# Split feed-forward weights kept in a scratch and read back by three of four blocks

## What was changed

Two scratches in HBM hold both halves of every split chunk. A slot's two halves are one tile now, so both move in one transfer of 1 MB. Block 0 loads and splits as before, and stores each split chunk; each slot's next load waits for that store. Blocks 1 to 3 load both halves from the scratch and wait for the store of the chunk; the splits on ScalarE, VectorE and GpSimd are left out there, and TensorE waits for the transfer. The diff, without the places that only pass the new names on:

```diff
@@ -102,6 +102,8 @@
     kT_d = nc.dram_tensor("kT_scratch", [2, SBW, TOK], F32R).ap()
     kcT_d = nc.dram_tensor("kcT_scratch", [2, SBW, PAST], F32R).ap()
     mixT_d = nc.dram_tensor("mixT_scratch", [2, D, TOK], F32R).ap()
+    gu_d = nc.dram_tensor("gate_up_scratch", [2 * FC, P, 2, D], F32R).ap()
+    dw_d = nc.dram_tensor("down_scratch", [FC, P, 2, D], F32R).ap()
     vp_d = nc.dram_tensor("v_scratch", [HEADS, PT, P, 2 * HD], F32R).ap()
     vs_d = nc.dram_tensor("v_sample_scratch", [HEADS, DEC, 2 * HD], F32R).ap()
     vc_d = nc.dram_tensor("v_cache_scratch", [HEADS, CT, P, 2 * HD], F32R).ap()
...
@@ -197,10 +199,19 @@
         assert size % 32 == 0
         return lo, nc.alloc_sbuf_tensor_at(n + "_raw", [P, *dims], F32, offset=nc.sbuf_base - size)
 
-    gw = [[sb(ctx, f"gw_hi{u}", [P, KD, P], F32R), *twice(f"gw_lo{u}", (KD, P))] for u in range(4)]
+    def split(n, dims):
+        both = sb(ctx, n, [P, 2, *dims], F32R)
+        size = 4
+        for x in dims:
+            size *= x
+        assert size % 32 == 0
+        raw = nc.alloc_sbuf_tensor_at(n + "_raw", [P, *dims], F32, offset=nc.sbuf_base - size)
+        return [both[:, 0], both[:, 1], raw, both]
+
+    gw = [split(f"gw{u}", (KD, P)) for u in range(4)]
     gw3_from = nc.sbuf_base - 8 * KD * P
     dw_from = nc.sbuf_base
-    dw = [[sb(ctx, f"dw_hi{u}", [P, D], F32R), *twice(f"dw_lo{u}", (D,))] for u in range(2)]
+    dw = [split(f"dw{u}", (D,)) for u in range(2)]
     hT = [[sb(ctx, f"hT_hi{u}", [P, XW], F32R), *twice(f"hT_lo{u}", (XW,))] for u in range(2)]
 
 
@@ -416,6 +427,8 @@
 
     g_loaded = [sem(f"g_loaded{u}") for u in range(4)]
     d_loaded = [sem(f"d_loaded{u}") for u in range(2)]
+    g_stored = [sem(f"g_stored{u}") for u in range(4)]
+    d_stored = [sem(f"d_stored{u}") for u in range(2)]
     g_hi, g_lo, u_lo, d_hi, d_lo = (sem(n) for n in ("g_hi", "g_lo", "u_lo", "d_hi", "d_lo"))
     gate_up, sig, silu, prod, h_hi, h_lo, down, summed = (
         sem(f"f_{n}") for n in ("gate_up", "sig", "silu", "prod", "h_hi", "h_lo", "down", "sum"))
@@ -562,6 +575,8 @@
         return bank[(GU_BANK if n == 0 else Z_BANK) + g]
 
     d_before = [2 * PAIRS * sum(tiles_of(a) for a in range(b)) for b in range(BLOCKS + 1)]
+
+    PER = 4 * PAIRS
 
     def downs_done(b, p):
 
@@ -743,6 +758,13 @@
                     sp.wait_ge(nat_stored, nat_stored_before(8 * BLOCKS))
                     sp.wait_ge(tails_stored, 128)
                     sp.wait_ge(vc_stored, 16 * CT)
+                if 4 <= L < PER + 4:
+                    sp.wait_ge(g_stored[L % 4], 16 * (L // 4))
+                if L >= PER:
+                    sp.wait_ge(g_stored[L % 4], 16 * (L % PER // 4 + 1))
+                    sp.dma_start(r32(gw[L % 4][3][:].rearrange("p j k f -> p (j k f)")),
+                                 r32(gu_d[L % PER].rearrange("p j x -> p (j x)"))).then_inc(g_loaded[L % 4], 16)
+                    return
                 sp.dma_start(gw[L % 4][2][:], (w_gate, w_up)[g].rearrange("(k p) f -> p k f", p=P)
                              [:, :, f * P:(f + 1) * P]).then_inc(g_loaded[L % 4], 16)
 
@@ -755,7 +777,26 @@
                     all_stored(BLOCKS - 1)
                 for e in range(2):
                     f = 2 * p + e
+                    if b == 0 and p or b == 1 and p == 0:
+                        sp.wait_ge(d_stored[e], 16 * (p or PAIRS))
+                    if b:
+                        sp.wait_ge(d_stored[e], 16 * (p + 1))
+                        sp.dma_start(r32(dw[e][3][:].rearrange("p j x -> p (j x)")),
+                                     r32(dw_d[f].rearrange("p j x -> p (j x)"))).then_inc(d_loaded[e], 16)
+                        continue
                     sp.dma_start(dw[e][2][:], w_down[f * P:(f + 1) * P, :]).then_inc(d_loaded[e], 16)
+
+            def store_gate(L):
+
+                sp.wait_ge((g_lo, u_lo)[L % 2], L // 2 + 1)
+                sp.dma_start(r32(gu_d[L].rearrange("p j x -> p (j x)")),
+                             r32(gw[L % 4][3][:].rearrange("p j k f -> p (j k f)"))).then_inc(g_stored[L % 4], 16)
+
+            def store_down(p):
+                for e in range(2):
+                    sp.wait_ge(d_lo, 2 * p + e + 1)
+                    sp.dma_start(r32(dw_d[2 * p + e].rearrange("p j x -> p (j x)")),
+                                 r32(dw[e][3][:].rearrange("p j x -> p (j x)"))).then_inc(d_stored[e], 16)
 
             def store_y(b, t):
                 sp.wait_ge(shifted, ln_tiles[ln_index(2, b)] + t + 1)
@@ -899,6 +940,7 @@
             for S in range(FP, FP + 2):
                 projection_stores(S)
             load_gate(2)
+            store_gate(0)
             for b in range(BLOCKS):
                 for p in range(PAIRS):
                     pair = PAIRS * b + p
@@ -908,12 +950,20 @@
                             load_gate(4 * pair + 3)
                         if i == 0 and p == 0 and b:
                             load_parameters(2, b - 1)
+                        if i == 1 and p and b == 0:
+                            store_down(p - 1)
+                        if i == 3 and b == 0:
+                            store_gate(4 * p + 1)
                         background(next(slot))
                     if more:
                         load_gate(4 * pair + 4)
                     if p:
                         for d in range(2 * tiles_of(b)):
+                            if d == 2 and b == 0:
+                                store_gate(4 * p + 2)
                             background(next(slot))
+                    elif b == 0:
+                        store_gate(4 * p + 2)
                     for i in range(4):
                         if i == 0:
                             load_down(b, p)
@@ -923,13 +973,19 @@
                     for i in range(4):
                         if i == 0 and more:
                             load_gate(4 * pair + 5)
+                        if i == 2 and b == 0:
+                            store_gate(4 * p + 3)
                         background(next(slot))
                     for i in range(4):
                         if i == 0 and more:
                             load_gate(4 * pair + 6)
+                        if i == 1 and b == 0 and p < PAIRS - 1:
+                            store_gate(4 * p + 4)
                         if p == 1 and b:
                             store_y(b - 1, i)
                         background(next(slot))
+                if b == 0:
+                    store_down(PAIRS - 1)
                 if b < BLOCKS - 1:
                     for d in range(2 * BT):
                         background(next(slot))
@@ -942,6 +998,10 @@
                 sp.dma_start(ys[:, cols], acc_s[SAMPLE_ROWS, cols]).then_inc(y_stored, 16)
             sp.wait_ge(y_stored, 16 * (BT * BLOCKS + 2))
             sp.wait_ge(o_stored, 16 * o_issues[-1])
+            for u in range(4):
+                sp.wait_ge(g_stored[u], 16 * PAIRS)
+            for e in range(2):
+                sp.wait_ge(d_stored[e], 16 * PAIRS)
 
         @block.tensor
         def _(pe):
...
@@ -1176,7 +1236,10 @@
                 pair = PAIRS * b + p
                 L = 4 * pair + 2 * e + g
                 if i == 0:
-                    pe.wait_ge((g_lo, u_lo)[g], L // 2 + 1)
+                    if b:
+                        pe.wait_ge(g_loaded[L % 4], 16 * (L // 4 + 1))
+                    else:
+                        pe.wait_ge((g_lo, u_lo)[g], L // 2 + 1)
                     if g == 0 and pair + e:
                         pe.wait_ge(silu, 2 * pair + e)
                     if g == 1 and pair + e:
@@ -1201,7 +1264,11 @@
                 index = downs_done(b, p - 1) + d
                 if d == 0:
                     pe.wait_ge(h_lo, 2 * pair + 2)
-                    pe.wait_ge(d_lo, 2 * pair + 2)
+                    if b:
+                        for e in range(2):
+                            pe.wait_ge(d_loaded[e], 16 * (pair + 1))
+                    else:
+                        pe.wait_ge(d_lo, 2 * pair + 2)
                 if index >= 2:
                     pe.wait_ge(summed, index - 1)
                 for e in range(2):
@@ -1334,10 +1401,14 @@
                     (attention, mixing)[kind](b, s)
 
             def gate_hi(L):
+                if L >= PER:
+                    return
                 act.wait_ge(g_loaded[L % 4], 16 * (L // 4 + 1))
                 act.activation(gw[L % 4][0][:], gw[L % 4][2][:], ACT.Copy).then_inc(g_hi, 1)
 
             def down_hi(pair, e):
+                if pair >= PAIRS:
+                    return
                 act.wait_ge(d_loaded[e], 16 * (pair + 1))
                 act.activation(dw[e][0][:], dw[e][2][:], ACT.Copy).then_inc(d_hi, 1)
 
...
```

(10 more changed lines are left out.)

## What the kernel has to compute

```python
h = x @ w_in                                     # -> q, k, v, u
a_out = _stick_breaking(q, k_all, v_all, start_pos)
p_out, new_pool = _pool_mix(u, pool_hist, start_pos, pool_w, pool_scale)
mix = jnp.concatenate([a_out, p_out], axis=-1) @ w_out
x1 = _layer_norm(ALPHA * x + mix, ln1_g, ln1_b)
ffn = (jax.nn.silu(x1 @ w_gate) * (x1 @ w_up)) @ w_down
y = _layer_norm(ALPHA * x1 + ffn, ln2_g, ln2_b)
```

## The kernel as it stood

| what | value |
|---|---|
| median of 3 runs | 2817.24 us (2815.66 to 2817.45) |
| the profiled execution's own time / its span | 2819.01 us / 2817.2 us |
| busy: TensorE, VectorE, ScalarE, GpSimd | 94%, 54%, 39%, 38% |
| matmuls of gate and up (L1193), first and last start | 652.2 us, 2783.5 us |
| four products of block 3 in the chain of waits (192 matmuls) | 24.11 us |
| time of the packets on the main queue, share of 16 engines | 43.6% |
| HBM read, written | 303.33 MB, 68.09 MB |
| a 512 KB load of w_gate, w_up, w_down, issue to landing | 3.9 us, 4.0 us, 4.4 us |
| mean granted clock (1.00 is full speed) | 0.974 |
| granted clock 400 to 800 us, 800 to 1000 us, 1000 to 1100 us | 0.95, 0.89, 1.00 |

### Its profile

How to read it: one execution, slowest core, us unless ns; L and a number is a source line. 1 busy time by engine, 2 the same in 40 slices (tenths; PEclk the granted TensorE clock), 3 DMA queues, 4 the chain that set the end, 5 groups by cost and what they waited for, 6 DMA issues and landing times.

```text
span 2817.2 us, 38701 instructions
## 1 busy us (share of the span) xinstructions
PE 2656.3 (94%) x14586; PEld 2272.3 (81%) x14586; DVE 1534.0 (54%) x2098; ACT 1093.5 (39%) x1868; POOL 1073.5 (38%) x949
## 2 busy tenths in 40 slices
PE   8988898998899999999999999999999998999997
PEld 8966797787677897877778878778877897999996
DVE  4466444777332436677764357777766345433335
ACT  3344324565221224565542245554554213222222
POOL 2344224565231215556442155464553213422222
PEclk9999999999996999999999999999999999999999
DMA  6686865674343624434425243344422612322221
GB/s 193 184 234 192 268 198 180 191 232 126 97 131 97 197 73 133 117 118 131 131 72 191 81 133 108 101 130 134 116 86 80 190 61 90 108 80 90 83 83 70
DMA packets 458183, 373.97 MB, mean 133 GB/s; under 512 B 29447, under 2 KB 391295, under 8 KB 457998
## 3 DMA queue, kind: packets, MB, share of 16 engines
q1 hardware_dynamic: 457998, 371.50, 43.6%
HBM read 303.33 MB, written 68.09 MB: 132 GB/s over the span
## 4 chain that ended last, share of the span: by engine, by line
PE 81%; DVE 6%; issue 5%; DMA 3%; ACT 3%; POOL 2%; SPq 1%; DVEq 0%; ACTq 0%; POOLq 0%
PE bank L1193 33%; PE bank L1209 17%; PE bank L1107 10%; PE bank L1047 7%; PE bank L970 4%; PE bank L1014 4%; PE bank L986 3%; DVE left L1592 2%; DMA gw_lo_raw<-in_w_in_dram 1%; ACT bank L1291 1%; ACT beta L1290 1%; DVE acc L1685 1%; PE bank L1006 1%; POOL acc L1990 1%; DMA k_st<-kcT_scratch 1%
## 5 line engine op out<-in xcount | busy, mean ns | idle before, releaser
L1193 PE MATMUL bank<-x1T,gw_hi 128*128 128x512 f32 (+1 forms) x3520 | 950.5, 359 | 2.6 <-issue 2.5
L1193 PEld LDWEIGHTS bank<-x1T,gw_hi 128*128 128x128 f32 x3520 | 611.3, 190 | 84.4 <-issue 3.1
L1193 PE MATMUL bank<-x1T,gw_lo 128*128 128x512 f32 (+1 forms) x1760 | 624.7, 355 | 0.0
L1983 POOL TENSOR_TENSOR beta<-beta,left 128x512 f32<-128x512 f32 (+2 forms) x326 | 359.3, 1102 | 478.8 <-DVE left L1592 478.0
L1999 POOL TENSOR_TENSOR gw_lo<-gw_lo_raw,gw_hi 128x1024 fp32r<-128x1024 f32 x88 | 213.6, 2427 | 580.2 <-ACT gw_hi L1338 580.2
L1592 DVE TENSOR_TENSOR_SCAN left<-bank,left,zero_t 128x512 f32<-128x512 f32 (+2 forms) x326 | 364.2, 1117 | 99.7 <-ACT bank L1291 84.5
L1107 PE MATMUL bank<-x1T,gw_hi 128*128 128x256 f32 (+2 forms) x1472 | 367.8, 342 | 26.9 <-POOL gw_lo L2012 24.3
L1281 ACT ACTIVATE aT<-bank 128x512 fp32r<-128x512 f32 (+2 forms) x326 | 173.6, 533 | 558.6 <-PE bank L986 521.3
L1193 PEld LDWEIGHTS bank<-x1T,gw_lo 128*128 128x128 f32 x1760 | 334.3, 190 | 48.9
L1583 DVE TENSOR_TENSOR aT<-bank,aT 128x512 fp32r<-128x512 f32 (+2 forms) x326 | 197.5, 606 | 263.4 <-ACT aT L1281 262.3
L1685 DVE TENSOR_TENSOR acc<-bank,acc 128x512 f32<-128x512 f32 x320 | 216.5, 685 | 228.2 <-PE bank L1209 228.0
(11 more groups left out here) (163 smaller groups left out, 3796.5 us busy)
## 6 DMA issues: line engine op xcount, KB each, us to landing
gw_lo_raw<-in_w_gate_dram SPq DMA_DIRECT2D x88, 512.0 KB, 3.9
gw_lo_raw<-in_w_up_dram SPq DMA_DIRECT2D x88, 512.0 KB, 4.0
dw_lo_raw<-in_w_down_dram SPq DMA_DIRECT2D x88, 512.0 KB, 4.4
gw_lo_raw<-in_w_in_dram SPq DMA_DIRECT2D x64, 512.0 KB, 4.8
k_st<-kT_scratch SPq DMA_DIRECT2D x160, 128.0 KB, 2.9
v_st<-v_scratch SPq DMA_DIRECT2D x80, 256.0 KB, 3.6
acc<-in_x_prompt_dram SPq DMA_DIRECT2D x32, 512.0 KB, 6.1
q_st<-qT_scratch SPq DMA_DIRECT2D x128, 128.0 KB, 3.1
```

The costliest lines, as they stand in the source:

```text
L1193: m = pe.matmul(gu_bank(g, n)[:, 0:w], gw[L % 4][a][:, k, :], x1T[x][:, k, first:first + w], start=k == 0 and s == 0, stop=k == KD - 1 and ...
L1983: pool.tensor_tensor(x[:, 0:w], x[:, 0:w], left[n % RL][:, 1:w + 1], ALU.mult).then_inc(a_done, 1)
```

## Expected

TensorE was taken to bound the kernel where the change acts. 2817 - 9 (VectorE waits saved) + 4 (stores delaying attention's loads) = 2812 us, with a range of 2797 to 2830 us.

## Measured

Slower: a run takes 0.59% more time than it did.

The kernel with the change takes 2831.79 us (median of 7 runs, 2826.01 to 2836.28); before, 2817.24 us (median of 7 runs, 2812.54 to 2819.76). The ratio is 1.0059, with a 95% interval of 1.0047 to 1.0072: 0.6% slower. The profiled execution took 2831.48 us and has a span of 2829.7 us.

The account below looks back on a forecast made before the run.

Parts of the forecast that it names:

- What bounds the kernel: Blocks 1 to 3: TensorE bounds, busy 94% of the span; of some 50 us of waits, none for a split weight.
- The gain, forecast as 9 us: Blocks 1 to 3, down products: a third of TensorE's 28.9 us of waits for late VectorE saved, about 9 us.
- The longer loads of blocks 1 to 3, forecast to hide: Blocks 1 to 3: 1 MB loads instead of 512 KB, 104 MB more, should hide within a slot's about 18 us.
- The stores, forecast as 4 us: Block 0: 69 MB of stores lengthen the sample's attention waits, 11.6 and 3.4 us, by a quarter to a third.
- The way to the other side, 2830 us: Block 0: SyncE queues for splits, attention waits double, clock stays low; 15 to 20 us lost; slower by over 0.2%: 0.23.

## Afterwards

### Why the time went up, and where the prediction went wrong

The main cause is that block 0 writes 69 MB through the one queue that also brings what TensorE needs next. With the stores of block 0 alone the kernel took 25.5 us more than before; with the same stores cut to a sixteenth of their bytes, 2.0 us more (interval of the ratio 0.9995 to 1.0014). Where the stores stand decides what they cost: with all of them in block 1 the kernel took 8.1 us more, and with the stores of the down weights moved away from the loads of the sample's keys, still in block 0, 12.8 us more. The splits that the change saves give back 11.9 us, measured with the doubled loads of blocks 1 to 3 alone and no store. The two halves make 13.6 us, and the change was 14.6 us slower.

The forecast was 2812 us, a little faster, with a range of 2797 to 2830 us. Measured were 2831.8 us.

**What bounds the kernel.** The prediction said that TensorE does, and that it waits for no split weight in blocks 1 to 3. That was right. GpSimd lost 339 us of work, ScalarE 187 us and VectorE 98 us, and none of this shows as time of its own.

**The gain, forecast as 9 us.** 11.9 us were measured, but not where the prediction had them, so the near hit is in part luck. It said that a third of TensorE's 28.9 us of waits for VectorE ahead of the down products would go. With the doubled loads alone they are 18.7 + 5.9 + 1.6 = 26.2 us: 2.7 us went. Most of the gain comes where one block ends and the next begins. Between the matmuls that started at 1234.5 and 1345.0 us, 1798 and 1860 us, and 2309 and 2367 us before, the kernel with the loads alone gains 5.7, 4.7 and 4.1 us, 14.5 us together; 6.1 us are lost again at block 3's mixing. In the three stretches TensorE stood idle for 20.4 us before and for 10.6 us with the loads alone, so 9.8 of the 14.5 us are idle time. The first of them, before and with the loads alone (length, busy time per engine with TensorE first, granted clock, DMA share, GB/s):

```profile
1234.54:1345.04 110.50, 103.82 (x501) 82.39 (x500) 86.98 (x104) 64.52 (x116) 68.56 (x68) 1.00 0.44 131
1228.20:1333.02 104.82, 102.22 (x501) 82.78 (x500) 76.99 (x99) 53.20 (x104) 43.27 (x60) 1.00 0.61 203
```

What held TensorE up there is in the chain of waits, here between 2310 and 2380 us, first before, then with the doubled loads alone (which are some 13 us further in the program at that time):

```profile
by line: PE bank L1209 24.3%; PE bank L1193 20.1%; PE bank L1047 12.2%; issue 10.6%; POOL acc L1990 6.8%; PE bank L1071 5.9%; POOL gw_lo L1999 4.8%; DVE acc L1685 3.8%; DVE stats L1605 3.4%; ACT acc L1316 1.6%; ACT x1T L1370 1.6%; DVE x1T L
```

```profile
by line: PE bank L1233 49.9%; PE bank L1253 22.6%; PE bank L1108 5.3%; issue 4.7%; DVE acc L1735 3.8%; PE bank L1084 3.7%; DVE stats L1653 3.4%; ACT x1T L1418 1.6%; DVE x1T L1850 1.0%; DVE hT_lo_raw L1716 1.0%; DVE hT_lo L1723 1.0%; ACT hT_
```

Before, GpSimd's addition of the norm's bias (6.8%) and a split (4.8%) are on the chain; afterwards no step of GpSimd is among its larger parts. So at this edge the layer norm and the splits had stood one behind the other on GpSimd. At the first edge that addition (5.4%) and a split of the down weights (2.4 us) are on the chain before as well, and with the loads alone no step of GpSimd is. At the middle one the only split of any length on the chain is one of 1.1 us on VectorE, and where most of its 4.7 us come from stays open. The view of waits did not show where to look, since it spreads this over small rows that the prediction left out: the waits after 1060 us for which the profile shows no cause (listed as "issue") fall from 15.0 to 10.0 us, and one for GpSimd, 1.1 us, goes.

**The longer loads of blocks 1 to 3, forecast to hide.** They do ahead of the gate, up and down products. But at one place they hold up others: at the mixing of block 3, TensorE waits 4.4 us for mixT and 6.1 us are lost, with the loads alone too.

**The stores, forecast as 4 us.** This is the step that failed: "Stores ahead of these loads, each of 1 MB, may make that a quarter to a third longer". "That" are the waits for the keys and values of the sample's attention, 11.6 and 3.4 us. The mechanism was named and its size missed by a factor of six: the stores cost 25.5 us. Two things were left out.

First, what the waits become. Those for keys grew from 13.4 to 25.2 us (11.6 + 1.8 before, where the prediction left out the 1.8 us for keys of the prompt; 19.3 + 5.9 after), one of them new; those for the sample's values did not (3.4 and 3.1 us). The same 500 matmuls at the attention, before and after, in the columns of the view above:

```profile
688.44:821.12 132.68, 114.30 (x503) 91.54 (x502) 52.41 (x69) 36.33 (x60) 40.54 (x33) 0.94 0.44 125
685.85:836.65 150.80, 120.59 (x503) 96.29 (x501) 52.42 (x69) 36.35 (x60) 40.59 (x33) 0.88 0.67 228
```

Of the 18.1 us lost, 11.8 us are idle time of TensorE (18.4 before, 30.2 after), and 6.3 us are the same matmuls taking longer, with the granted clock down from 0.94 to 0.88. The granted clock of a stretch is a mean of its two levels, 1.2 and 2.4 GHz. In the chain of waits after, six matmuls of a down product right behind the wait for keys that ends at 763.2 us take 2.56 us, and the same six took 1.38 us before: TensorE comes out of the longer wait at the lower clock.

Second, the mixing of the next block was not looked at; the sum took its cost at nothing, without a reason. At some 950 us it loads 6 MB of its own within a few products. With the stores among them, SyncE takes 5.48 us to issue one load of 512 KB that it issued in 0.37 us before, the next raw gate chunk lands late, ScalarE waits for it with the mixing's weights behind it, VectorE with their split behind that, and the sum of a down product stands behind VectorE. The chain of waits after, 955 to 985 us:

```profile
950.34 5.48 SPq L768
...
955.86 3.48 SPq L792
...
959.91 9.81 DMA gw_raw<-in_w_gate_dram
...
970.81 1.81 ACT wo_hi L1391
...
976.06 0.61 DVE acc L1758
```

TensorE stands still for 5.5 us at its end, and 7.8 us are lost there: 5.4 us of idle time and 2.3 us of longer matmuls, with the clock at 0.94 where it was 1.00. With all stores in block 1 instead, 6.9 of the 8.1 us were lost at block 2's mixing.

**The way to the other side, 2830 us.** The prediction's strongest rival was that SyncE stands in line for splits before it issues the attention's loads, that each of the sample's waits doubles and that the clock stays low for longer, for 15 to 20 us. Its time was nearly right, by luck in part. The attention did lose 18.1 us, but the rival had neither the 7.8 us at the mixing nor the larger gain, and these go opposite ways. Its reason was half right. The waits for keys nearly doubled, those for the values did not grow. Standing in line for splits was not what cost it: with stores of a sixteenth of the bytes SyncE stood in that line for 22.6 us, and the kernel took 2.0 us more. The clock did fall at both places, but between them it was no lower than before (0.82 and 0.83).

What stays open: how much of the keys' delay is SyncE's longer issuing and how much is the stores' data ahead of theirs, and whether stores issued by another engine would have spared SyncE's time. Neither was tried. The Trainium skill says in "DMA: Bandwidth & Descriptors", under "Issuing engines are not separate DMA queues", that transfers of all issuing engines run on the same 16 DMA engines and interleave; by that, another issuer would save only SyncE's time. No run here shows it.

### What to carry to other kernels

Work taken off engines that are not the bottleneck is worth only what the chain of waits shows. Here 12 us came of some 620 us taken off; look for it at the edges between stages, not in the sum of waits. A transfer is paid at whatever stands behind it in the queue: before adding stores, list the loads that TensorE already waits for and keep megabytes from standing directly ahead of them. Nor should they stand right ahead of a load that waits for them to land: with the stores of the down weights moved to such a place, SyncE waited 66 us for them. Two cheap runs tell bytes from order and place: keep the order and cut the bytes, then keep the bytes and move them.

### What the runs showed of the hardware

Issuing took longer where large transfers had just gone into the queue. Between 650 and 1060 us, the durations of SyncE's issue instructions add up as follows, from the traces:

```
kernel                        issues   sum us   over 2 us   longest us
before                           189    101.3           0         1.67
the change                       223    157.5           8         5.48
stores alone                     223    160.1           8         5.75
stores with 1/16 of the bytes    232    124.6           0         1.81
down stores moved                225    140.9           3         5.77
loads of blocks 1 to 3 alone     195    106.3           0         1.82
```

With the same stores in the program, the full ones keep SyncE for 35 us longer than the thin ones, in a stretch of time that holds nine issues fewer. Stores are not needed for it: at block 3's mixing the issue of a 1 MB load of w_out took 3.95 us before and 7.91 us with the doubled loads alone. The Trainium skill, "DMA: Bandwidth & Descriptors", section "Issuing engines are not separate DMA queues", calls the sequencer's time to start a transfer usually small relative to the transfer. In the quiet this trace agrees (0.37 us against 3.9 us to landing); in a burst it does not (5.48 us for the same 512 KB).

A load of 1 MB in pieces of 8 KB a partition landed in 4.8 us (median of 132), one of 512 KB in pieces of 512 bytes in 3.9 us: twice the bytes for 0.9 us. The down chunks gained less by it: their 1 MB in the same pieces took 6.9 us (median of 66, issued two at a time), their 512 KB 4.4 us before. The store of 1 MB took 7.8 us, in block 0 with its other traffic.

GpSimd's other instructions became shorter when its splits were gone. Between 1200 and 2250 us its copies of one column took 261 ns before and its additions of the bias 2742 ns. With the doubled loads alone, by form (busy, mean ns | idle before):

```profile
L2026 POOL COPY left<-left 128x1 f32<-128x1 f32 x136 | 26.3, 193 | 0.0
...
L2040 POOL TENSOR_TENSOR acc<-acc,bias 128x1024 f32<-128x1024 f32 x12 | 29.0, 2439 | 178.0 <-ACT acc L1360 178.0
```

The Trainium skill, "SBUF — State Buffer", section "Who interferes with whom", says that VectorE and GpSimd share one pair of ports that only one of them holds at a time, and that a VectorE instruction with two inputs in SBUF contends with GpSimd's reads; VectorE's gate splits had two such inputs. The shorter instructions agree with it, though no run here takes that cause by itself.
